# Dummy products in TensorE's waits, a shorter lead of transposed groups, and a last projection by rows over eight weight chunks

### What does this kernel compute?

```python
def retention_branch(x, w_in, w_out):          # third part; w_in 2048 x 12288, w_out 4096 x 2048
    q, k, v, gate = split(x @ w_in)
    ...                                        # rotary, decayed scores, group norm per head
    y = o * silu(gate)
    return y @ w_out

def second_block(x, ...):
    h = x
    for i in range(2):
        y = fox_branch(h, ...) if i == 0 else retention_branch(h, ...)
        h = layer_norm(ALPHA * h + y, ln_gain[i], ln_bias[i])   # mean and variance over 2048 features
    return h
```

### What was edited?

At the start TensorE makes 18 products of `ones` with `ones` into a bank that nobody reads, and ScalarE makes one small copy ahead of its first wait. Between the second and the third part TensorE makes 14 dummy products with the identity, then two groups of transposes (before: four), then 6 dummy products; the other six groups stand between the chunks. VectorE normalises the last 512 columns inside the first block. In the last output block before that norm the products go by rows: all of tokens 0 to 127, then all of tokens 128 to 255, and the adds and statistics follow by rows. At the end the last eight chunks (before: four), that is four of the eight tiles of heads, go by rows; four of these chunks are held in the space of `y_hi`, `y_lo`, `x_hi`, `x_lo` that is free by then. The variance of tokens 128 to 255 comes from VectorE's statistics per block (before: a square on ScalarE), and their second half is stored in two parts of 512 columns.

```diff
+WARM_START, WARM_NORM = 18, (14, 6)
+HELD = 8
...
-OUT_PARTS = ((0, 0), (0, D // 2), (1, 0), (1, D // 2))
+OUT_PARTS = ((0, 0, D // 2), (0, D // 2, D // 2), (1, 0, D // 2), (1, D // 2, COL), (1, 3 * COL, COL))
...
+        def parts(g):
+
+            j = g.base - (TOTAL - HELD)
+            if g.i is None and 0 <= j < HELD - SPLIT:
+                hi, lo, k = (y_hi, y_lo, 4 * j) if j < 2 else (x_hi, x_lo, 4 * j)
+                return (a[:, k:k + 4, :].rearrange("p k s -> p (k s)") for a in (hi, lo))
+            return w_hi[:, g.base % SPLIT, :], w_lo[:, g.base % SPLIT, :]
...
-            out_blocks(Count(TOTAL - RET_OUT), ret_out_v, 8 * RET_GROUPS - 8, 6)
-            out_blocks(Count(TOTAL - NOUT), ret_out_v, 8 * RET_GROUPS - 2, 2)
-
-            def store(k, t, c):
+            out_blocks(Count(TOTAL - RET_OUT), ret_out_v, 8 * RET_GROUPS - 8, 4)
+            out_blocks(Count(TOTAL - HELD), ret_out_v, 8 * RET_GROUPS - 4, 4)
...
+                var = row_stat[:, t, 2:3] if t == 0 else mv[:, 1, 1:2]
+                nc.gpsimd.tensor_tensor(row_stat[:, t, 2:3], var, pconst[:, 1:2], ALU.add)\
...
-                    if build and c + 4 < 8:
-                        xt(build, c + 4)
+                    ahead = 2 if build == 3 else 4
+                    if build and c + ahead < 8:
+                        xt(build, c + ahead)
...
-            def xt_start(phase):
-                for j in range(4):
-                    xt(phase, j)
+            def warm(n, lhs, rhs):
+
+                for _ in range(n):
+                    mm(M[2][:, 0:P], lhs, rhs, True, True)
+
+            def last_rows(g, blk, y0):
+
+                par, slot = blk.base % 2, g.base % SPLIT
+                pe.wait_ge(drained[par], blk.over(2).at())
+                pe.wait_ge(lo_done, g.at(1))
+                for t in range(TOK):
+                    for k in range(KC):
+                        wh, wl = w_hi[:, slot, k * COL:(k + 1) * COL], w_lo[:, slot, k * COL:(k + 1) * COL]
+                        yh, yl = y_hi[:, y0 + k, t * P:(t + 1) * P], y_lo[:, y0 + k, t * P:(t + 1) * P]
+                        mm(acc[par][t][:], yh, wh, k == 0, False)
+                        mm(acc[par][t][:], yh, wl, False, False)
+                        done = mm(acc[par][t][:], yl, wh, False, k == KC - 1)
+                    done.then_inc(first_row if t == 0 else used, 1)
 
             def last_out(g, blk, y0, phase):
 
                 for s in range(NOUT):
+                    if phase == 3 and s == NOUT - 1:
+                        last_rows(g.plus(s), blk.plus(s), y0)
+                        continue
...
+            pe.wait_ge(ones_set, 1)
+            warm(WARM_START, ones[:], ones[:])
...
-            xt_start(3)
+            warm(WARM_NORM[0], ident[:], ident[:])
+            xt(3, 0)
+            xt(3, 1)
+            warm(WARM_NORM[1], ident[:], ident[:])
...
-            out_blocks(Count(TOTAL - RET_OUT), Count(last), 0, 6, last_head, 0, (x_hi, x_lo))
+            out_blocks(Count(TOTAL - RET_OUT), Count(last), 0, 4, none, 0, (x_hi, x_lo))
+            last_head(1)
 
             def rows_out(t, nb):
 
                 if t == 0:
-                    pe.wait_ge(lo_done, TOTAL - NOUT + nb + 1)
                     block_out(pe, Count(last + 2 + nb // 2))
                 else:
                     pe.wait_ge(row_add, nb + 1)
-                o, slot = row_bank(nb), (TOTAL - NOUT + nb) % SPLIT
-                for k in range(KC):
-                    wh, wl = w_hi[:, slot, k * COL:(k + 1) * COL], w_lo[:, slot, k * COL:(k + 1) * COL]
-                    xh, xl = x_hi[:, 6 + k, t * P:(t + 1) * P], x_lo[:, 6 + k, t * P:(t + 1) * P]
-                    mm(o, xh, wh, k == 0, False)
-                    mm(o, xh, wl, False, False)
-                    done = mm(o, xl, wh, False, k == KC - 1)
+                o = row_bank(nb)
+                for c in range(2):
+                    g = Count(TOTAL - HELD + 2 * nb + c)
+                    if t == 0:
+                        pe.wait_ge(lo_done, g.at(1))
+                    hi, lo = parts(g)
+                    for k in range(KC):
+                        wh, wl = hi[:, k * COL:(k + 1) * COL], lo[:, k * COL:(k + 1) * COL]
+                        kt = 4 + 2 * c + k
+                        xh, xl = x_hi[:, kt, t * P:(t + 1) * P], x_lo[:, kt, t * P:(t + 1) * P]
+                        mm(o, xh, wh, kt == 4, False)
+                        mm(o, xh, wl, False, False)
+                        done = mm(o, xl, wh, False, kt == 7)
                 done.then_inc(row_mm, 1)
...
+                if g.i is None and g.base >= TOTAL - HELD:
+
+                    act.wait_ge(used, TOTAL - RET_OUT if g.base < TOTAL - SPLIT else g.base + 1 - HELD)
+                elif g.plus(1 - SPLIT).some():
                     act.wait_ge(used, g.at(1 - SPLIT))
-                a_(w_hi[:, g.base % SPLIT, :], raw[:, g.base % RAW, :], ACT.Copy).then_inc(hi_done, 1)
+                hi, _ = parts(g)
+                a_(hi, raw[:, g.base % RAW, :], ACT.Copy).then_inc(hi_done, 1)
...
+                ahead = 2 if phase == 3 else 4
+                for j in range(ahead):
                     xt_out(phase, j)
                     if phase == 0 and j < LEAD:
                         split(g, j)
                 for s in range(CH):
                     split(g, s + LEAD)
-                    if s + 4 < 8:
-                        xt_out(phase, s + 4)
+                    if s + ahead < 8:
+                        xt_out(phase, s + ahead)
...
+            act.wait_ge(ones_set, 1)
+            a_(sums[:], ones[:, 0:TOK], ACT.Copy)
...
-            for t in range(TOK):
-                act.wait_ge(row_mean, 2 * t + 2)
-                a_(z[:, 0:2, :, :].rearrange("p b t c -> p (b t c)"), res[:, t, :], ACT.Square, scale=D ** -0.5,
-                   bias=row_stat[:, t, 1:2], accum_out=row_stat[:, t, 2:3]).then_inc(row_var, 1)
+            act.wait_ge(row_mean, 2)
+            a_(z[:, 0:2, :, :].rearrange("p b t c -> p (b t c)"), res[:, 0, :], ACT.Square, scale=D ** -0.5,
+               bias=row_stat[:, 0, 1:2], accum_out=row_stat[:, 0, 2:3]).then_inc(row_var, 1)
...
+                hi, lo = parts(g)
+                V.tensor_tensor(lo, raw[:, g.base % RAW, :], hi, ALU.subtract).then_inc(lo_done, 1)
...
+                    if phase == 3 and s == 0:
+                        normalise(3 * COL, COL)
...
+                    if phase == 3 and nb == NOUT - 1:
+                        last_rows(g.plus(1 + nb), blk.plus(nb), nb)
+                        continue
                     add_out(g.plus(1 + nb), blk.plus(nb), nb)
                     after(nb)
+
+            def last_rows(g, blk, nb):
+
+                par, c = blk.base % 2, slice(nb * COL, (nb + 1) * COL)
+                for t in range(TOK):
+                    if t == 0:
+                        v.wait_ge(first_row, 1)
+                    else:
+                        v.wait_ge(used, g.at())
+                    add = V.tensor_tensor(res[:, t, c], acc[par][t][:], res[:, t, c], ALU.add)
+                    if t == TOK - 1:
+                        add.then_inc(drained[par], 1)
+                        block_out(v, blk)
+                    else:
+                        link(add)
+                    link(V.bn_stats(stats[:, t, nb, :], res[:, t, c]))
...
+            normalise(COL, COL)
             xt_out(3, 0)
-            normalise(COL, COL)
+            split(g, 1)
             xt_out(3, 1)
-            split(g, 1)
             normalise(2 * COL, COL)
-            xt_out(3, 2)
             split(g, 2)
-            normalise(3 * COL, COL)
-            xt_out(3, 3)
-            v.wait_ge(xn_ready, NOUT + 1)
...
+            v.wait_ge(xn_ready, NOUT + 1)
...
-            out_slots(Count(TOTAL - RET_OUT), Count(last), 6)
-            split(Count(TOTAL - 1), 0)
+            out_slots(Count(TOTAL - RET_OUT), Count(last), 4)
+            split(Count(TOTAL - HELD), LEAD)
+            split(Count(TOTAL - HELD), LEAD + 1)
...
+                if t == 0:
+                    V.scalar_tensor_tensor(res[:, t, c], row_bank(nb), 1.0, res[:, t, c], ALU.mult, ALU.add,
+                                           accum_out=row_sums[:, t, nb:nb + 1]).then_inc(row_add, 1)
+                    return
+                V.tensor_tensor(res[:, t, c], row_bank(nb), res[:, t, c], ALU.add).then_inc(row_add, 1)
+                v.wait_ge(row_add, NOUT + nb + 1)
+                done = V.bn_stats(stats[:, t, nb, :], res[:, t, c])
+                if nb == NOUT - 1:
+                    link(done)
+                    V.bn_aggr(mv[:, t, :], stats[:, t, :, :].rearrange("p a b -> p (a b)")).then_inc(row_var, 1)
...
-            def row_centre(t, h):
-
-                if h == 0:
-                    v.wait_ge(row_mean, 2 * t + 2)
-                    v.wait_ge(row_var, t + 1)
-                c = slice(h * D // 2, (h + 1) * D // 2)
```

(90 more changed lines are left out.)

### Where does the old version spend its time?

How to read it: one execution, slowest core, us unless ns; L and a number is a source line. 1 busy time by engine, 2 the same in 40 slices (tenths; PEclk the granted TensorE clock), 3 DMA queues, 4 the chain that set the end, 5 groups by cost and what they waited for, 6 DMA issues and landing times.

```text
span 2367.5 us, 30514 instructions
## 1 busy us (share of the span) xinstructions
PE 2334.6 (99%) x10702; PEld 1925.4 (81%) x10702; DVE 1491.1 (63%) x1978; ACT 1158.5 (49%) x1532; POOL 45.8 (2%) x60
## 2 busy tenths in 40 slices
PE   8999999999999999999999999998999999999997
PEld 7788888888888888888888888877888888888886
DVE  5566576666666666668556666687556456456556
ACT  5444545555555555555454444445444434444443
POOL 0000000000000000000000000000000000000000
PEclk9999999999999999999999999999999999999999
DMA  8556546666666666665699659855756655665644
GB/s 312 159 159 211 165 153 181 187 183 193 184 182 188 189 196 187 185 188 171 213 178 178 187 176 170 177 178 162 230 168 180 191 172 177 196 186 161 195 151 142
DMA packets 220232, 434.46 MB, mean 184 GB/s; under 512 B 13345, under 2 KB 13505, under 8 KB 219377
## 3 DMA queue, kind: packets, MB, share of 16 engines
q1 hardware_dynamic: 218240, 422.76, 61.7%
q0 software_dynamic: 1616, 10.44, 1.2%
q10 hardware_dynamic: 288, 0.10, 0.0%
HBM read 431.05 MB, written 2.11 MB: 183 GB/s over the span
## 4 chain that ended last, share of the span: by engine, by line
PE 96%; DVE 2%; ACT 1%; issue 0%; DMA 0%; DVEq 0%; POOL 0%; ACTq 0%
PE acc L501 90%; PE mix L501 3%; PE mix L768 1%; DVE w_lo L1339 1%; DVE res L1350 1%; PE mix L556 0%; PE mix L614 0%; PE mix L867 0%; PE mix L845 0%; PE mix L630 0%; PE mix L645 0%; DMA arena<-in_x_cols 0%; ACT heads L938 0%; DVE arena L1626 0%; DVE arena L1631 0%
## 5 line engine op out<-in xcount | busy, mean ns | idle before, releaser
L1339 DVE TENSOR_TENSOR w_lo<-raw,w_hi 128x1024 fp32r<-128x1024 f32 x794 | 967.8, 1223 | 582.0 <-ACT w_hi L938 577.9
L938 ACT ACTIVATE w_hi<-raw 128x1024 fp32r<-128x1024 f32 x795 | 840.7, 1059 | 755.2 <-PE acc L501 723.4
L501 PE MATMUL acc<-w_hi,x_hi 128*128 128x512 f32 x2368 | 946.1, 400 | 8.8 <-DVE w_lo L1339 8.8
L501 PE MATMUL acc<-w_hi,x_lo 128*128 128x512 f32 x2368 | 925.4, 391 | 0.0
L501 PE MATMUL acc<-w_lo,x_hi 128*128 128x512 f32 x2368 | 923.5, 390 | 0.0
L501 PEld LDWEIGHTS acc<-w_hi,x_hi 128*128 128x128 f32 x2368 | 446.1, 188 | 100.3 <-issue 12.5
L501 PEld LDWEIGHTS acc<-w_hi,x_lo 128*128 128x128 f32 x2368 | 445.5, 188 | 95.7
L501 PEld LDWEIGHTS acc<-w_lo,x_hi 128*128 128x128 f32 x2368 | 446.5, 189 | 89.5 <-issue 1.4
L501 PE MATMUL acc<-w_hi,y_hi 128*128 128x512 f32 x800 | 316.5, 396 | 3.4 <-DVE y_lo L1480 2.1
L501 PE MATMUL acc<-w_hi,y_lo 128*128 128x512 f32 x800 | 311.7, 390 | 0.0
L501 PE MATMUL acc<-w_lo,y_hi 128*128 128x512 f32 x800 | 311.5, 389 | 0.0
(11 more groups left out here) (164 smaller groups left out, 997.8 us busy)
## 6 DMA issues: line engine op xcount, KB each, us to landing
raw<-in_ret_w_in SPq DMA_DIRECT2D x192, 512.0 KB, 4.0
raw<-in_w_up SPq DMA_DIRECT2D x176, 512.0 KB, 3.9
raw<-in_fox_w_in SPq DMA_DIRECT2D x128, 512.0 KB, 5.3
raw<-in_w_down SPq DMA_DIRECT2D x88, 512.0 KB, 4.5
raw<-in_w_in SPq DMA_DIRECT2D x80, 512.0 KB, 3.7
raw<-in_ret_w_out SPq DMA_DIRECT2D x64, 512.0 KB, 4.2
raw<-in_w_out SPq DMA_DIRECT2D x32, 512.0 KB, 3.8
raw<-in_fox_w_out SPq DMA_DIRECT2D x32, 512.0 KB, 4.5
```

Of the source, the lines that this page charges most:

```text
L501: return nc.tensor.matmul(o, l, r, start=start, stop=stop)
L938: return nc.scalar.activation(o, i_, f, **kw)
L1339: V.tensor_tensor(w_lo[:, a, :], raw[:, g.base % RAW, :], w_hi[:, a, :], ALU.subtract)\
```

### How fast was the old version?

| | |
|---|---|
| time, median of 3 | 2368.58 us (2367.89 to 2368.8) |
| the profiled execution | 2369.71 us, span 2367.5 us |
| TensorE products busy | 2334.6 us (99%) |
| TensorE weight loads | 1925.4 us (81%) |
| VectorE busy | 1491.1 us (63%) |
| ScalarE busy | 1158.5 us (49%) |
| DMA | 434.46 MB, mean 184 GB/s |
| chain that ended last | TensorE 96%, VectorE 2%, ScalarE 1% |
| TensorE's waits | 8.8 us once on `w_lo`, 7.6 us in two on the normalised `res`, 2.1 us on `y_lo`, 1.0 us on `res` |
| mean granted clock | 0.996 |

### Faster or slower?

New time over old: 0.9974, so close to no change.

| | before | changed |
|---|---|---|
| median | 2368.8 us (9 runs, 2367.89 to 2369.9) | 2362.17 us (9 runs, 2361.37 to 2364.11) |
| profiled execution | 2369.71 us, span 2367.5 | 2361.47 us, span 2359.3 |
| mean granted clock | 0.996 | 0.999 |

The ratio is 0.9974, 95% interval 0.9966 to 0.9983: 6.6 us faster, 0.28%. The two profiled executions differ by 8.2 us. The nine times of the changed kernel are not spread evenly: five lie from 2361.37 to 2362.17 us, four from 2363.36 to 2364.11.

A forecast was written before the change was run, and what follows sets the result against it. TensorE, busy for 99% of the span, was taken to bound the kernel; gains where it waits, 2.7 (start) + 3.6 (norm) + 2.4 (end) = 8.7 us, turn 2368.6 into 2359.9 us, between 2357.0 and 2363.4.

The forecast's parts named there:

- 13 products at 0.43 us apart: Start: products ran 0.43 us apart until 14.49; 18 dummy products were to lift the pace to 0.23, gaining 2.6 us.
- the earlier table load: Start: the x_hi start hangs on the identity's landing, so loading the table earlier was to give about 0.1 us.
- The feared delay: Start, way to slower: dummies run at the slow pace and hold chunk 0 back by 3 us; slower had chance 0.03.
- The granted clock of 1.00: Start: clock reading noted over products 0.43 us apart until 14.49, which then ran 0.23 apart.
- 2.5 us for two groups ahead: Norm: third part's chunk 0 waits for two transposed groups instead of four, gaining 2.5 us.
- 1.9 for the dummies: Norm: nine products started 0.43 us apart until 1611.95; the dummies were to give 1.9 us more.
- 0.8 back for two more groups between chunks: Norm: two more transposition groups stand between chunks, costing 0.4 us each, 0.8 in all.
- row-wise adds in the last block: Before the norm: claimed to help little, as VectorE was busy there without a gap.
- 13.5 us become 11.1: End: row 0 finishes during row 1's products and row 1's variance comes from statistics; 2.4 us saved.
- the last store's tail: End: the smaller store was to take 2.8 us, the last step to 2365.1.
- the square of 2.0 us on ScalarE: End: listed after the last product (2354.03), between a delayed add and four passes of 1.24 us.
- The rival of late held chunks: End: eight held chunks, used every 1.36 us instead of 2.7, arrive late, costing up to 10.9 us; slower had chance 0.03.

### Why the prediction came out right, and what it left out

The forecast was 2359.9 us, 8.7 less than 2368.6, with a range of 2357.0 to 2363.4. The median was 2362.17 us: in the range, in the right direction, and 6.6 us gained instead of 8.7. Three of the nine executions, 2363.49 to 2364.11 us, lie above the range.

What makes the kernel faster are three gains of like size, each shown by undoing one: without the dummy products of the start it took 2364.54 us (2.4 more), without those of the norm 2364.33 (2.2 more), with the end of before 2364.42 (2.25 more). Two transposition groups ahead instead of four add 0.7 us by the traces. Each of the three kernels also had a longer pause in the retention loop than the changed one in its profiled execution (0.6 to 0.9 us more, told below), so the medians alone would not settle it. The traces measure each gain at its own place and agree: 2.4 us at the start, 2.3 at the norm, 2.2 at the end.

- *Start: 13 products at 0.43 us apart would run at 0.23, 2.6 us, and the earlier table load gives 0.1.* Right for the products: the last product before the norm came 2.76 us earlier in the profiled pair, 2.71 of it by the pace. The 0.1 for the table load isn't isolated: the first product came 0.05 us earlier. The feared delay didn't come: the 18 dummies took 5.99 us and ended at 7.1, and the first product stayed at 8.76 us, held by its operands. The granted clock of 1.00 that the forecast read over the slow products stood for the absence of a record, not for full clock. The size is in part the execution's own: the trace's first record of full clock came 5.9 us after the first product in the kernel before, 5.3 us after it in the one without the start dummies, and 4.7 us after it in the kernel before with idle waits put ahead of its first product. The Trainium skill says in "TensorE: Matmul & The Clock Gate", "Part 1: The HAM clock gate", that the number of slow products varies from run to run of one kernel. The traces agree: the same 18 dummies took between 5.99 and 6.98 us in five profiled executions that have them unchanged.

- *Norm: 2.5 us for two groups ahead, 1.9 for the dummies, 0.8 back for two more groups between chunks, together 3.6.* The sum was right, 3.65 us in the pair, by two misses that cancel. The 2.5 us held without dummies: with two groups ahead and no dummies, chunk 0 started 9.1 us after the last product of the second part instead of 11.55, which is 2.4. But 1.0 and not 0.8 was given back between chunks, so 1.4 us were left up to the first pass of the loop, and the dummies then added 2.3 and not 1.9. In the other order the split is another: with dummies in place the two groups are worth 1.7 us at chunk 0 and 0.7 in the end. The term of 2.5 us was read from a trace in which the clock was at 0.50 over those very transposes (1.97 us for eight of them, 1.04 at full clock); with dummies around them the longer way of four groups is 1.0 us shorter by itself. The two gains overlap, and whichever goes in first takes the common part.

- *The row-wise adds in the last block help little.* Right: from the last product's start to the end of the last statistics it takes 3.1 us (1593.65 to 1596.73), and before it took 3.0, since VectorE works there without a gap.

- *End: from the last product's start 13.5 us become 11.1, 2.4 saved.* 11.3 us, 2.2 saved; the last store's tail, forecast at 2.8 us, took 3.1 as before. One reading behind the forecast was wrong: it listed the square of 2.0 us on ScalarE among the steps after the last product. The square ended at 2358.08 us, in the shadow of VectorE, which worked on tokens 0 to 127 until 2359.6 in the kernel before. By the traces the gain comes from doing that work before the last product: 2.14 us of it are VectorE's earlier end. No run tests the order of the rows and the variance apart. The rival of late held chunks, priced at up to 10.9 us, wasn't there: the 96 products of the last 21.8 us, the first uses of the held chunks among them, run at 0.23 us apart without a wait.

- *The baseline.* The forecast took the terms from an execution of 2369.71 us and subtracted them from 2368.6. That execution was 0.9 us slower than the median of 2368.8, and the changed kernel's profiled one 0.7 us faster than its median. So the 2.1 us that are missing are 0.5 by which the pair's 8.2 us fall short of 8.7, and 1.6 by which the two executions differ from their medians.

- *What no term spoke of: the change moves the retention loop in TensorE's instruction stream.* The middle of the retention part is a loop of two passes. Before, its second pass ran with no instruction load at all; now its instructions are loaded again, and TensorE pauses at the jump, which cost 0.4 us in the profiled execution. With the loop moved by 55 idle instructions and all else kept, the pause and the ten or so extra packets were gone, and so was the group of executions at 2363.4 to 2364.1 us: 2361.27 to 2362.2, median 2361.87. The kernel before got the loads and a pause of 0.7 us by 96 idle instructions ahead of the loop. With 20 and 8 dummies at the norm TensorE paused for 3.4 us in two parts, behind which the clock fell too: 2363.6 us, though more dummies should have helped. That the slower executions of the changed kernel are those with a longer pause, of some 2 us, is an inference: the group was gone in three kernels without loads, whose twenty executions lie within 1 us in each, and two kernels with the loop at one place paused for 0.4 and 1.0 us. No trace shows a slower execution, and a spread alone is no sign of loads, as the kernel before spreads over 2.5 us (28 executions) without any. The Trainium skill says in "Runtime: NRT & Kernel Launch", "Instruction fetch mechanics", that a taken branch whose target isn't held forces a load of it before execution goes on, that blocks have 16 KiB, and that TensorE holds 128 KiB. The traces agree on the stall (0.4 to 1.3 us at the jump in the kernels that loaded, the one with 3.4 us aside) and on the block size (55 packets, 0.90 MB). The same section puts the window at two blocks. Here a loop of 6.8 blocks ran its second pass without a load in four kernels, where its first instruction was number 15 or 223 of its block, and with loads in six, where it was number 87 to 199; so the measurement decides, and more than two blocks can be kept. What decides between the two cases stays open: the loop reaches into eight blocks from 199 and from 223 alike.

- *The clock at the norm is not secured in every execution.* In one (with the end of before) it fell to 0.50 for 3.4 us in spite of the dummies, behind the 2 us in which TensorE still idles, at a cost of 0.7 us. With 24 dummies at the start and 20 and 8 at the norm, which leave 0.6 us idle there and move the loop to a place without loads too, six executions lay within 0.4 us of each other, at 2361.3.

### What carries over to other kernels?

Before two gains at one place are added up, ask whether the second was measured while the first one's cause was there: a path at half clock looks longer than it will be once the clock is held. When instructions are added ahead of a hardware loop, compare the instruction packets of the page and the time from pass to pass; if packets appear in the later passes, move the loop before judging the change. And take terms and baseline from the same execution. An operation that the change removes saves time only if the engine that waits for it had nothing else to do.

### What did the runs show of the hardware?

- A loop of 1,730 TensorE instructions repeats free of instruction loads at some places in the stream and not at others; the price was 0.4 to 4.6 us for one jump in the profiled executions, the largest with a fall of the clock in it, and six dummy products 1,900 us earlier decided it.
- Satisfied waits aren't free on TensorE: 192 of them, 96 instructions in the compiled program, took from 5.8 us (when ScalarE was released by the same transfer) to 16.3 us, an estimate of 0.11 us an instruction from one execution. Behind dummy products they hardly showed: with 56 waits there the first product came at 8.94 us, against 8.76 without.
- In one execution the clock fell 0.3 us after a pause of TensorE of 2.5 us, and the dummies themselves run at the lower level when it is low (six in 2.77 us, not 1.50, in another).
- The clock's first record in a trace comes when it first rises: at 14.7 us in the kernel before and at 4.7 us with dummy products from 1.07 us on.
